# The first weight unit of a two-block kernel: loaded in quarters, split between the input copies, multiplied tile by tile

## The chip, the cores and the metric

One core of one Trainium2 chip. The metric is device microseconds for one execution of the whole program; the time before is the median of three runs.

## The reference

Two transformer blocks on x of 512 tokens and 1024 features, all in float32. What the change touches is the head of the first block:

```
def rmsnorm(x, g):
    xf = x.astype(jnp.float32)
    y = xf * lax.rsqrt(jnp.mean(xf * xf, axis=-1, keepdims=True) + EPS)
    return (y * g.astype(jnp.float32)).astype(x.dtype)
...
        h = rmsnorm(x, pre_mix_g[l])
        z = jnp.einsum('btd,dc->btc', h, w_in[l])
        q_p, f_p, i_p, g_p, gate_b, gate_c, conv_h = jnp.split(z, split_pts, axis=-1)
```

`w_in` has 1024 rows and 3584 columns. Behind it come the recurrent mixer, a gated convolution and a feed-forward block, and the second block with pooling, latent attention and four feed-forward layers. None of that is changed.

## The kernel before

The activations stand transposed: `xT` holds eight tiles of 128 features x 512 tokens. Every matrix product runs as three float32r products (`three`, lines 1183 to 1185 for the line numbers of the profile): each operand is kept as a rounded high part and the remainder, `whi` and `wlo` for weights, `xghi` and `xglo` for the gained x, and `wlo`\*`xghi`, `whi`\*`xglo` and `whi`\*`xghi` are summed in PSUM.

Weights come in units of 256 columns by all eight k tiles (1 MB). There are two slots; unit n uses slot n % 2. For each unit SP issues a transfer into `raw` (line 466, `load`), ACT rounds it into `whi` (`split_hi`, line 721, 128x2048), and DVE, or GpSimd (POOL) in some stages, subtracts to get `wlo` (`split_lo`, line 1767 on DVE, 585 on POOL). The semaphores of a unit count in fours, and PE waits for the fourth. A unit gives two groups of 128 output features; a group is 24 matmuls of 512 columns (eight k tiles, three products) in one bank of the ring of four.

The opening, engine by engine; each engine works through its own list in the order written:

- SP: four transfers of x, then the units 0 and 1 of `w_in`, then the masks and two small constants, then unit 2 once `wlo` of slot 0 is done.
- PE: 32 transposes of x (line 1221) into all eight banks, then `up_unit(0)`: the first group waits tile by tile for `xglo`, then the second group. Then `sum_norm("pre_mix")`, which sums the squares over partitions (lines 1201, 1205, 1207) and waits for the last add, then `turn_vectors` (lines 1229 to 1231), then `up_unit(1)`, and from there unit after unit. The norm's factor R is not needed by the products: it is multiplied in when DVE takes a group out of its bank (line 1895).
- DVE: eight copies of x out of the banks (line 1790), then the whole `split_lo` of unit 0, then eight `xglo` tiles (`xg_lo`, line 1778), then `split_lo` of unit 1, casts of the constants, and the groups as they come.
- ACT: `split_hi` of unit 0, then for each tile `xghi` (`xg_hi`, line 741) and its square (`square`, line 736), then `split_hi` of unit 1, the root of the norm, and `split_hi` of unit 2.
- POOL: `sum_squares` (line 600), six adds into `acc`; the eighth square stays in `sq` and is summed by PE. A square from the fifth on waits for adds, as `sq` has two places.

```
            def sum_squares(name, splits=()):
...
                for k in range(1, ADDS[name] + 1):
                    if k == 4 and splits:
                        split_lo(splits[0], 1)
                    pool.wait_ge(square_ready, DT * j + k + 1)
...
                    nc.gpsimd.tensor_tensor(acc[:, :], a0, tile(sq, k % 2), ALU.add).then_inc(acc_added, 1)
```

Of the kernel before, what the change touches and what calls it, by code (L numbers as in the profile page):

```python
# [5 lines left out]
F32 = mybir.dt.float32  # L6
# [3 lines left out]
ACT = mybir.ActivationFunctionType  # L10
ALU = mybir.AluOpType
AX_X = mybir.AxisListType.X

P = 128
T = 512
D = 1024
DT = D // P
# [3 lines left out]
UC = 256  # L21
# [108 lines left out]
def build(nc, A, out):  # L130
    ctx = ExitStack()
    with ctx:
# [3 lines left out]
        def sem(name):  # L136
            return ctx.enter_context(nc.semaphore(name))
# [139 lines left out]
        first_row_loaded = sem("first_row_loaded")  # L277
        first_turned = sem("first_turned")
        first_gain = sem("first_gain")
        rows_loaded = sem("rows_loaded")  # L280
        ident_loaded = sem("ident_loaded")
        consts_loaded = sem("consts_loaded")
# [119 lines left out]
        def slot(t, n, kt=DT, width=UC):  # L402

            return t[:, n * UNIT:n * UNIT + kt * width].rearrange("p (k c) -> p k c", k=kt)
# [10 lines left out]
        def split_count(n, s):  # L415

            return 2 * (n - s) + 4
# [33 lines left out]
        def _(sp):  # L451
# [5 lines left out]
            def load(n, s, pieces):  # L457

                if not (isinstance(n, int) and n < 2):
                    sp.wait_ge(wlo_ready[s], split_count(n, s) - 4)  # L460
                for dst, src in pieces[:-1]:
                    sp.dma_start(dst, src).then_inc(part_loaded, 16)
                    parts[0] += 16
                if len(pieces) > 1:
                    sp.wait_ge(part_loaded, parts[0])
                sp.dma_start(*pieces[-1]).then_inc(raw_ready[s], 16)
# [3 lines left out]
            for j, part in enumerate([1, 0, 5, 6, 4, 3, 2]):  # L470
                for u in range(2):
                    c0 = part * 512 + u * UC
                    load(2 * j + u, u, [(slot(raw, u), win[:, :, c0:c0 + UC])])
                if j == 0:
                    for dst, name in ((wide_masks, "masks"), (wide_causal, "causal"), (perm, "perm")):
                        sp.dma_start(dst[:, :], A[name]).then_inc(consts_loaded, 16)
# [100 lines left out]
        def _(pool):  # L577
# [3 lines left out]
            def split_lo(n, s):  # L581

                pool.wait_ge(whi_ready[s], split_count(n, s))
                c = slice(s * UNIT, (s + 1) * UNIT)
                nc.gpsimd.tensor_tensor(wlo[:, c], raw[:, c], whi[:, c].bitcast(F32), ALU.subtract  # L585
                                        ).then_inc(wlo_ready[s], 4)

            def sum_squares(name, splits=()):

                j = NORM[name]  # L590
                if j:
                    pool.wait_ge(sums_ready, j)
                for k in range(1, ADDS[name] + 1):
                    if k == 4 and splits:
                        split_lo(splits[0], 1)
                    pool.wait_ge(square_ready, DT * j + k + 1)
                    a0 = sq[:, 0:T] if k == 1 else acc[:, :]
                    if k > 1:
                        pool.wait_ge(acc_added, ADDED[name] + k - 1)
                    nc.gpsimd.tensor_tensor(acc[:, :], a0, tile(sq, k % 2), ALU.add).then_inc(acc_added, 1)  # L600
                if splits:
                    split_lo(splits[1], 1)
# [40 lines left out]

                return [UB[name] + 2 * nk * (i + 1) + 1 for i in range(2)]

            sum_squares("pre_mix")

            pool.wait_ge(decay_vec, 2 + HH * TC)
# [51 lines left out]
        def _(a):  # L701
# [14 lines left out]
            def split_hi(n, s, signal=None, value=None):  # L716

                a.wait_ge(raw_ready[s], (n - s) * 8 + 16)
                if signal is not None:
                    a.wait_ge(signal, value)  # L720
                nc.scalar.activation(whi[:, s * UNIT:(s + 1) * UNIT], raw[:, s * UNIT:(s + 1) * UNIT],  # L721
                                     ACT.Copy).then_inc(whi_ready[s], 4)
# [6 lines left out]
            def square(name, k, t, at=None):  # L729

                after = ADDED[name] + (0 if k < 2 else max(1, k - 2))
                if after > 0:
                    a.wait_ge(acc_added, after)
                if k == 1:
                    last_square_read(name)
                nc.scalar.activation(tile(sq, k % 2), tile(t, k if at is None else at), ACT.Square).then_inc(square_ready, 1)

            def xg_hi(signal, value, t, gain, k, w=None, dst=None):

                a.wait_ge(signal, value)  # L740
                nc.scalar.activation(tile(xghi if dst is None else dst, k), tile(t, k), ACT.Copy,
                                     scale=1.0 if gain is None else col(gain, k if w is None else w)
                                     ).then_inc(xghi_ready, 1)

            split_hi(0, 0)
            a.wait_ge(first_gain, 1)
            for k in range(DT):
                xg_hi(evacuated, k + 1, xT, "pre_mix_g", k)
                square("pre_mix", k, xT)
            split_hi(1, 1)  # L750

            def root(name, dst=None, sums=None):

# [416 lines left out]
        def _(pe):  # L1170
# [20 lines left out]
            def sum_norm(name):  # L1191

                j = NORM[name]
                pe.wait_ge(acc_added, ADDED[name] + ADDS[name])
                if j:
                    pe.wait_ge(rstd_log, j)
                parts = [acc[:, :]] + ([sq[:, T:2 * T]] if ADDS[name] < DT - 1 else [])
                for n, part in enumerate(parts):
                    if n:
                        pe.wait_ge(square_ready, DT * (j + 1))  # L1200
                    m = nc.tensor.matmul(stat[:, :], ones[:, :], part, start=(n == 0), stop=(n == len(parts) - 1))
                m.then_inc(sums_ready, 1)
                if j == 0:
                    for c in range(TC):
                        nc.tensor.matmul(misc[:, c:c + 1], acc[:, c * P:(c + 1) * P], ones[:, 0:1],
                                         start=True, stop=False)
                        m = nc.tensor.matmul(misc[:, c:c + 1], sq[:, T + c * P:T + (c + 1) * P], ones[:, 0:1],
                                             start=False, stop=True)
                    m.then_inc(rcol_sums, 1)
# [16 lines left out]
            def turn_vectors():  # L1226

                pe.wait_ge(rows_loaded, 16 * (len(VECTORS) + 1))
                nc.tensor.transpose(banks[6][:, 0:NVEC], rows[0:NVEC, 0:P], ident[0:NVEC, 0:NVEC])
                nc.tensor.transpose(banks[6][:, P:P + 88], rows[0:88, P:2 * P], ident[0:88, 0:88])  # L1230
                nc.tensor.transpose(banks[6][:, P + 88:P + 132], rows[0:44, 2 * P:3 * P], ident[0:44, 0:44]
                                    ).then_inc(cols_turned, 1)

            def up_unit(n, s, g, xg, order=range(DT)):

                unit_ready(n, s)
                w, wl = slot(whi, s), slot(wlo, s)
                for f in range(2):
                    bank_free(g + f)
                    bank = ring[(2 * s + f) % RING][:, :]  # L1240
                    for pos, k in enumerate(order):
                        if f == 0 and s == 0:
                            pe.wait_ge(xg_ready, XG[xg] + pos + 1)
                        m = three(bank, w[:, k, f * P:(f + 1) * P], wl[:, k, f * P:(f + 1) * P],
                                  tile(xghi, k), tile(xglo, k), pos == 0, pos == DT - 1)
                    m.then_inc(groups_done, 1)
# [39 lines left out]

            g = GB["w_in"]
            pe.wait_ge(ones_ready, 2)
            up_unit(0, 0, g, "w_in")
            sum_norm("pre_mix")  # L1290
            turn_vectors()
            up_unit(1, 1, g + 2, "w_in")
            g += 4
            for n in range(2, 12):
                up_unit(n, n % 2, g, "w_in")
# [466 lines left out]
        def _(v):  # L1762
            def split_lo(n, s):

                v.wait_ge(whi_ready[s], split_count(n, s))
                c = slice(s * UNIT, (s + 1) * UNIT)
                nc.vector.tensor_tensor(wlo[:, c], raw[:, c], whi[:, c].bitcast(F32), ALU.subtract  # L1767
                                        ).then_inc(wlo_ready[s], 4)
# [16 lines left out]

            v.wait_ge(first_turned, 1)
            nc.vector.tensor_copy(cols[:, 0:DT], banks[7][:, 0:DT]).then_inc(first_gain, 1)
            for k in range(DT):
                v.wait_ge(groups_done, k + 1)
                nc.vector.tensor_copy(tile(xT, k), banks[k][:, :]).then_inc(evacuated, 1)  # L1790
            split_lo(0, 0)
            v.wait_ge(first_gain, 1)
            for k in range(DT):
                xg_lo("w_in", k, k, tile(xT, k), "pre_mix_g")
            split_lo(1, 1)
            v.wait_ge(ident_loaded, 16)
            v.wait_ge(consts_loaded, 16 * 3)
            nc.vector.tensor_copy(identb[:, :], ident[:, :])
# [735 lines left out]
```

## Time and profile before

| | |
|---|---|
| median of three runs | 2418.27 us |
| lowest and highest | 2418.26 and 2418.93 us |
| the profiled execution's own time | 2418.04 us |
| its span, first to last instruction | 2416.2 us |
| mean granted TensorE clock | 0.990 |
| PE, DVE, ACT, POOL busy | 97%, 69%, 42%, 37% of the span |

The span is a little shorter than the execution's own time, as it runs from the first to the last instruction. PE is busy nearly throughout, so a wait of another engine matters only where PE stands behind it.
### The profile page before, as it was taken

What the parts mean: (1) busy time and instruction counts of PE and PEld (TensorE: products, weight loads), DVE (VectorE), ACT (ScalarE), POOL (GpSimd) and SP (SyncE); (2) the same over time, 40 slices, a digit from 0 to 9 for tenths busy, and PEclk for the clock granted to TensorE, in tenths of its full rate; (3) what the DMA queues carried; (4) which work ended last, traced back from release to release, by engine and by line L of the source; (5) the groups of instructions that cost most, each with busy time, mean ns of one, the idle gap of its engine ahead of it and who ended that gap; (6) DMA issues with size and microseconds to landing.
All of it is one profiled execution on the core that took longest, in us unless ns stands there. A gap on an engine that the chain in (4) does not pass through costs nothing. (4 is left out here: it accounts for less than half of the span.)

```text
span 2416.2 us, 33623 instructions
## 1 busy us (share of the span) xinstructions
PE 2342.2 (97%) x13500; PEld 2023.8 (84%) x13500; DVE 1678.2 (69%) x1629; ACT 1011.1 (42%) x1258; POOL 899.9 (37%) x460
## 2 busy tenths in 40 slices
PE   7999899999989999999999999999989999999998
PEld 6889678778779999989999879999856668799997
DVE  5788578773289687768687669687776743596874
ACT  4324343342254344554354454344433332453443
POOL 1220322211148256348356228256221201383561
PEclk9999999999999999999999999999999999999999
DMA  4221223222323332323342333332310113233322
GB/s 153 72 81 58 70 72 103 87 99 96 100 66 106 109 122 81 93 73 109 110 129 72 97 105 101 110 123 78 91 46 22 35 52 93 86 96 110 123 84 83
DMA packets 217694, 217.11 MB, mean 90 GB/s; under 512 B 10594, under 2 KB 215009, under 8 KB 217569
## 3 DMA queue, kind: packets, MB, share of 16 engines
q1 hardware_dynamic: 217024, 215.14, 28.0%
q8 instruction: 92, 1.51, 0.3%
q14 instruction: 34, 0.27, 0.0%
q10 hardware_dynamic: 544, 0.20, 0.0%
HBM read 213.22 MB, written 2.10 MB: 89 GB/s over the span
## 5 line engine op out<-in xcount | busy, mean ns | idle before, releaser
L1177 PE MATMUL bank<-Xhi,wlo 128*128 128x256 f32 x1152 | 321.3, 279 | 0.0
L1178 PE MATMUL bank<-Xlo,whi 128*128 128x256 f32 x1152 | 321.2, 279 | 0.0
L1179 PE MATMUL bank<-Xhi,whi 128*128 128x256 f32 x1152 | 321.2, 279 | 0.0
L612 POOL TENSOR_TENSOR sums<-raw 128x512 f32<-128x512 f32 x72 | 145.3, 2018 | 428.2 <-DMA raw<-in_ffn_post_wg_dram 160.9
L908 ACT ACTIVATE whi<-raw 128x2048 fp32r<-128x2048 f32 x72 | 138.2, 1920 | 370.3 <-PE bank L1185 227.5
L721 ACT ACTIVATE whi<-raw 128x2048 fp32r<-128x2048 f32 x82 | 156.5, 1908 | 291.6 <-PE bank L1185 276.5
L1183 PE MATMUL bank<-xghi,wlo 128*128 128x512 f32 x624 | 248.7, 399 | 27.1 <-DVE xglo L1778 21.4
L585 POOL TENSOR_TENSOR wlo<-raw,whi 128x2048 fp32r<-128x2048 f32 x24 | 115.7, 4823 | 350.8 <-ACT whi L721 350.8
L1767 DVE TENSOR_TENSOR wlo<-raw,whi 128x2048 fp32r<-128x2048 f32 x58 | 134.0, 2310 | 160.0 <-ACT whi L721 159.9
L1185 PE MATMUL bank<-xghi,whi 128*128 128x512 f32 x624 | 244.7, 392 | 0.0
L1177 PE MATMUL bank<-Xhi,sxlo 128*128 128x256 f32 x864 | 242.0, 280 | 0.2
L1178 PE MATMUL bank<-Xlo,sxhi 128*128 128x256 f32 x864 | 240.9, 279 | 0.0
L1179 PE MATMUL bank<-Xhi,sxhi 128*128 128x256 f32 x864 | 240.9, 279 | 0.0
L1184 PE MATMUL bank<-xglo,whi 128*128 128x512 f32 x608 | 238.5, 392 | 0.0
L2063 DVE TENSOR_TENSOR wlo<-raw,whi 128x2048 fp32r<-128x2048 f32 x72 | 209.8, 2914 | 31.5 <-ACT whi L908 31.2
L1178 PEld LDWEIGHTS bank<-Xlo,whi 128*128 128x128 f32 x1152 | 216.6, 188 | 0.5
L1177 PEld LDWEIGHTS bank<-Xhi,wlo 128*128 128x128 f32 x1152 | 216.5, 188 | 0.5
L1179 PEld LDWEIGHTS bank<-Xhi,whi 128*128 128x128 f32 x1152 | 216.6, 188 | 0.0
L2156 DVE SCALAR_TENSOR_TENSOR xT<-bank,xT 128x512 f32<-128x512 f32 x128 | 86.3, 686 | 170.9 <-PE bank L1185 170.9
L2066 DVE TENSOR_TENSOR sxlo<-sums,sxhi 128x1536 fp32r<-128x1536 f32 x72 | 176.5, 2451 | 0.0
L1183 PEld LDWEIGHTS bank<-xghi,wlo 128*128 128x128 f32 x624 | 118.3, 190 | 60.4 <-issue 18.1
L613 POOL TENSOR_TENSOR raw<-raw 128x512 f32<-128x512 f32 x72 | 164.5, 2285 | 0.0
(352 smaller groups left out, 6063.5 us busy)
## 6 DMA issues: line engine op xcount, KB each, us to landing
raw<-in_ffn_w_up_dram SPq DMA_DIRECT2D x22, 1024.0 KB, 5.1
raw<-in_ffn_pre_wg_dram SPq DMA_DIRECT2D x22, 1024.0 KB, 5.4
raw<-in_ffn_pre_wu_dram SPq DMA_DIRECT2D x22, 1024.0 KB, 5.4
raw<-in_ffn_post_wg_dram SPq DMA_DIRECT2D x22, 1024.0 KB, 5.4
raw<-in_ffn_post_wu_dram SPq DMA_DIRECT2D x22, 1024.0 KB, 5.4
raw<-in_ffn_pre_wd_dram SPq DMA_DIRECT2D x24, 768.0 KB, 4.4
raw<-in_ffn_post_wd_dram SPq DMA_DIRECT2D x24, 768.0 KB, 4.4
raw<-in_w_in_dram SPq DMA_DIRECT2D x14, 1024.0 KB, 5.0
```

What stands on the lines that cost most here:

```text
L612: nc.gpsimd.tensor_tensor(s1, a21, a22, ALU.add).then_inc(adds_done[h], 1)
L613: nc.gpsimd.tensor_tensor(a21, a11, a21, ALU.subtract).then_inc(adds_done[h], 1)
L721: nc.scalar.activation(whi[:, s * UNIT:(s + 1) * UNIT], raw[:, s * UNIT:(s + 1) * UNIT], ACT.Copy).then_inc(whi_ready[s], 4)
L908: nc.scalar.activation(whi[:, h * UNIT:(h + 1) * UNIT], raw[:, h * UNIT:(h + 1) * UNIT], ACT.Copy).then_inc(whi_ready[h], 2)
L1177: nc.tensor.matmul(bank, wl, x, start=first, stop=False, skip_group_check=True)
L1178: nc.tensor.matmul(bank, w, xl, start=False, stop=False, skip_group_check=True)
L1179: return nc.tensor.matmul(bank, w, x, start=False, stop=last, skip_group_check=True)
L1183: nc.tensor.matmul(bank, wlo_, xhi, start=first, stop=False)
L1184: nc.tensor.matmul(bank, whi_, xlo, start=False, stop=False)
L1185: return nc.tensor.matmul(bank, whi_, xhi, start=False, stop=last)
L2063: nc.vector.tensor_tensor(wlo[:, c], raw[:, c], whi[:, c].bitcast(F32), ALU.subtract).then_inc(wlo_ready[h], 2)
L2066: nc.vector.tensor_tensor(sxlo[h][:, :], sums[h][:, :], sxhi[h][:, :].bitcast(F32), ALU.subtract).then_inc(wlo_ready[h], 2)
```

## The change

Unit 0 of `w_in` comes in four transfers of two k tiles each, with a semaphore each for the first three. ACT rounds it quarter by quarter, the second to fourth quarter ahead of the `xghi` of tiles 2, 4 and 6; only squares 0 and 1 stay among the `xghi` (behind tiles 4 and 5), and squares 2 to 7 follow behind the `split_hi` of unit 1. DVE copies two x tiles, subtracts the first quarter, and then does an `xglo` tile, a copy and, at every second tile, a quarter. Of unit 1's `wlo` DVE does the first half and POOL the second, between the second and the third add of the squares. PE runs unit 0 k by k, both groups' six matmuls at each tile; then it waits for unit 1, runs its first group, then the sums of the norm and the turned vectors, then its second group.

```diff
@@ sync @@
-                    load(2 * j + u, u, [(slot(raw, u), win[:, :, c0:c0 + UC])])
+                    if j == u == 0:
+                        for p in range(4):
+                            part_of = slice(2 * p, 2 * p + 2)
+                            sp.dma_start(slot(raw, 0)[:, part_of, :], win[:, part_of, c0:c0 + UC]
+                                         ).then_inc(first_part[p] if p < 3 else raw_ready[0], 16)
+                    else:
+                        load(2 * j + u, u, [(slot(raw, u), win[:, :, c0:c0 + UC])])
@@ gpsimd @@
-            def sum_squares(name, splits=()):
+            def sum_squares(name, splits=(), between=None):
...
+                    if k == 3 and between:
+                        between()
                     pool.wait_ge(square_ready, DT * j + k + 1)
...
-            sum_squares("pre_mix")
+            def second_half():
+
+                pool.wait_ge(whi_ready[1], split_count(1, 1))
+                c = slice(UNIT + UNIT // 2, 2 * UNIT)
+                nc.gpsimd.tensor_tensor(wlo[:, c], raw[:, c], whi[:, c].bitcast(F32), ALU.subtract
+                                        ).then_inc(wlo_ready[1], 2)
+
+            sum_squares("pre_mix", between=second_half)
@@ scalar @@
-            split_hi(0, 0)
+            def first_weights(p):
+
+                if p < 3:
+                    a.wait_ge(first_part[p], 16)
+                else:
+                    a.wait_ge(raw_ready[0], 16)
+                c = slice(p * 512, (p + 1) * 512)
+                nc.scalar.activation(whi[:, c], raw[:, c], ACT.Copy).then_inc(whi_ready[0], 1)
+
+            first_weights(0)
             a.wait_ge(first_gain, 1)
             for k in range(DT):
+                if k in (2, 4, 6):
+                    first_weights(k // 2)
                 xg_hi(evacuated, k + 1, xT, "pre_mix_g", k)
+                if k in (4, 5):
+                    square("pre_mix", k - 4, xT)
+            split_hi(1, 1)
+            for k in range(2, DT):
                 square("pre_mix", k, xT)
-            split_hi(1, 1)
@@ tensor @@
-            up_unit(0, 0, g, "w_in")
-            sum_norm("pre_mix")
-            turn_vectors()
-            up_unit(1, 1, g + 2, "w_in")
+            for k in range(DT):
+                pe.wait_ge(xg_ready, XG["w_in"] + k + 1)
+                pe.wait_ge(wlo_ready[0], k // 2 + 1)
+                for f in range(2):
+                    if k == 0:
+                        pe.wait_ge(evacuated, f + 1)
+                    m = three(ring[f][:, :], slot(whi, 0)[:, k, f * P:(f + 1) * P], slot(wlo, 0)[:, k, f * P:(f + 1) * P],
+                              tile(xghi, k), tile(xglo, k), k == 0, k == DT - 1)
+                    if k == DT - 1:
+                        m.then_inc(groups_done, 1)
+            unit_ready(1, 1)
+            for f in range(2):
+                bank_free(g + 2 + f)
+                for k in range(DT):
+                    m = three(ring[2 + f][:, :], slot(whi, 1)[:, k, f * P:(f + 1) * P],
+                              slot(wlo, 1)[:, k, f * P:(f + 1) * P], tile(xghi, k), tile(xglo, k), k == 0, k == DT - 1)
+                m.then_inc(groups_done, 1)
+                if f == 0:
+                    sum_norm("pre_mix")
+                    turn_vectors()
@@ vector @@
-            for k in range(DT):
+            def copy_x(k):
+
                 v.wait_ge(groups_done, k + 1)
                 nc.vector.tensor_copy(tile(xT, k), banks[k][:, :]).then_inc(evacuated, 1)
-            split_lo(0, 0)
+
+            def first_weights(p):
+
+                v.wait_ge(whi_ready[0], p + 1)
+                c = slice(p * 512, (p + 1) * 512)
+                nc.vector.tensor_tensor(wlo[:, c], raw[:, c], whi[:, c].bitcast(F32), ALU.subtract
+                                        ).then_inc(wlo_ready[0], 1)
+
+            copy_x(0)
+            copy_x(1)
+            first_weights(0)
             v.wait_ge(first_gain, 1)
             for k in range(DT):
                 xg_lo("w_in", k, k, tile(xT, k), "pre_mix_g")
-            split_lo(1, 1)
+                if k < DT - 2:
+                    copy_x(k + 2)
+                if k in (0, 2, 4):
+                    first_weights(k // 2 + 1)
+            v.wait_ge(whi_ready[1], split_count(1, 1))
+            c = slice(UNIT, UNIT + UNIT // 2)
+            nc.vector.tensor_tensor(wlo[:, c], raw[:, c], whi[:, c].bitcast(F32), ALU.subtract).then_inc(wlo_ready[1], 2)
```

## Rows read from the trace of the kernel before

**Rows 1.** The page: its head, and busy time by engine.

```profile
span 2416.2 us, 33623 instructions
PE 2342.2 (97%) x13500; PEld 2023.8 (84%) x13500; DVE 1678.2 (69%) x1629; ACT 1011.1 (42%) x1258; POOL 899.9 (37%) x460
```

**Rows 2.** Stretches behind unit 1: bounds, length, busy by engine, clock, DMA share, GB/s.

```profile
50.70:90.00 39.30, 39.30 (x191) 33.15 (x190) 28.43 (x35) 21.63 (x12) 5.80 (x2) 1.00 0.24 81
...
210.00:250.00 40.00, 40.00 (x219) 33.20 (x218) 25.19 (x37) 16.76 (x22) 1.29 (x1) 1.00 0.16 52
```

**Rows 3.** The same view in the opening, two stretches of unit 0.

```profile
19.60:23.90 4.30, 4.13 (x10) 2.98 (x11) 4.30 (x5) 3.85 (x8) 3.80 (x3) 0.50 0.67 229
24.20:29.40 5.20, 3.24 (x12) 1.67 (x11) 5.20 (x5) 4.28 (x6) 3.73 (x3) 0.99 0.00 0
```

**Rows 4.** Timeline of PE: start, duration, instruction, idle time before it.

```profile
19.77 0.76 PE L1183 MATMUL bank<-xghi,wlo 128*128 128x512 f32 x1 [8.16 <-DVE xglo L1778]
...
20.76 0.63 PE L1185 MATMUL bank<-xghi,whi 128*128 128x512 f32 x1
21.18 0.63 PE L1183 MATMUL bank<-xghi,wlo 128*128 128x512 f32 x1
...
35.77 1.02 PE L1201 MATMUL bank<-acc,ones 128*128 128x512 f32 x2
...
39.69 0.50 PE L1183 MATMUL bank<-xghi,wlo 128*128 128x512 f32 x1
...
50.71 0.39 PE L1183 MATMUL bank<-xghi,wlo 128*128 128x512 f32 x1
```

**Rows 5.** Timeline of DVE in the opening.

```profile
10.88 4.87 DVE L1790 COPY xT<-bank 128x512 f32<-128x512 f32 x8 [5.26 <-PE bank L1221]
15.68 2.28 DVE L1767 TENSOR_TENSOR wlo<-raw,whi 128x2048 fp32r<-128x2048 f32 x1
17.88 11.55 DVE L1778 SCALAR_TENSOR_TENSOR xglo<-xT,cols,xghi 128x512 fp32r<-128x512 f32 x8
...
41.78 2.29 DVE L1767 TENSOR_TENSOR wlo<-raw,whi 128x2048 fp32r<-128x2048 f32 x1
```

**Rows 6.** By tile (opening) and by line (whole span): duration min/median/max, first and last start.

```profile
L1778 DVE SCALAR_TENSOR_TENSOR xglo<-xT,cols,xghi x8: 737/1770/1775, 17.9 to 28.7; 128x512 fp32r<-128x512 f32 x8
...
L600 POOL TENSOR_TENSOR acc<-acc,sq x62: 1283/1335/2532, 19.8 to 2400.8; 128x512 f32<-128x512 f32 x62
...
L585 POOL TENSOR_TENSOR wlo<-raw,whi x24: 4497/4730/5543, 255.6 to 1936.4; 128x2048 fp32r<-128x2048 f32 x24
```

**Rows 7.** Timeline of POOL in the opening, the six adds.

```profile
16.59 2.49 POOL L600 TENSOR_TENSOR acc<-sq 128x512 f32<-128x512 f32 x1 [15.61 <-ACT sq L736]
19.82 8.39 POOL L600 TENSOR_TENSOR acc<-acc,sq 128x512 f32<-128x512 f32 x5 [0.74 <-ACT sq L736]
```

**Rows 8.** Timeline of ACT in the opening.

```profile
12.33 1.91 ACT L721 ACTIVATE whi<-raw 128x2048 fp32r<-128x2048 f32 x1 [10.31 <-DMA raw<-in_w_in_dram]
14.15 0.71 ACT L741 ACTIVATE xghi<-xT,cols 128x512 fp32r<-128x512 f32 x1
14.76 0.61 ACT L736 ACTIVATE sq<-xT 128x512 f32<-128x512 f32 x1
```

**Rows 9.** Line 466 up to 16 us: the first two weight transfers, issue and landing.

```profile
L466 SPq DMA_DIRECT2D raw<-in_w_in_dram x2: 650/1116/1582, 2.6 to 3.3; - x2
...
DMA to landing us min/median/max: 9.6/10.8/11.9
```

**Rows 10.** PE around a later idle stretch: two stretches, and the matmul that ended it.

```profile
1393.80:1396.40 2.60, 0.00 (x0) 0.00 (x0) 2.51 (x5) 2.60 (x4) 0.00 (x0) 1.00 0.81 269
1396.40:1399.80 3.40, 2.86 (x7) 2.31 (x8) 3.40 (x5) 1.96 (x3) 0.00 (x0) 0.50 0.31 105
...
1396.94 0.77 PE L1183 MATMUL bank<-Xhi,wlo 128*128 128x512 f32 x1 [3.18 <-DVE work L2324]
```

More of the change, by code:

```diff
@@ L279, in build @@
         first_gain = sem("first_gain")
+        first_part = [sem(f"first_part{p}") for p in range(3)]
         rows_loaded = sem("rows_loaded")
```

## The prediction

> **What bounds the kernel now.** I began with the head of the page: TensorE is busy for 2342.2 of 2416.2 us, so time falls only where PE is idle or slow, or does less [rows 1]. The change touches the opening, so the second view was the busy time by stretch. From 50.70 us, where unit 2 starts, PE is busy for all of 39.30 us, and further on for all of 40.00 us, at full clock [rows 2]: behind 50.7 us it runs without a break through its first stage, and whatever starts unit 2 earlier moves the rest by as much. The waits must therefore stand ahead of it, and they do: at 19.60 to 23.90 us PE works at clock 0.50, and at 24.20 to 29.40 us it is busy for 3.24 of 5.20 us while DVE is busy throughout [rows 3].
>
> PE in order of time gives the mile-stones [rows 4]: unit 0 starts at 19.77 us after an idle 8.16 us that the first `xglo` tile ended; the norm's sums start at 35.77, unit 1 at 39.69, unit 2 at 50.71. So the sums with the turned vectors take 39.69 - 35.77 = 3.92 us, and a unit of 48 matmuls takes 50.71 - 39.69 = 11.02 us, 0.23 us each at full clock. At clock 0.50 the step is 21.18 - 20.76 = 0.42 us. Unit 0 took 16.0 us, 5 us more than a dense unit. Together with the idle 8.16 us that is the 13 us which could be had at most.
>
> DVE tells why [rows 5]. It copies eight x tiles (10.88 us on, 4.87 us, 0.61 each), then subtracts for all of unit 0's weights (15.68, 2.28 us), and only then makes eight `xglo` tiles in 11.55 us. One `xglo` takes 737 ns undisturbed and 1770 ns in the median [rows 6]: its long ones lie beside GpSimd's adds of squares, whose five later ones take 8.39 us [rows 7]. The Trainium skill, SBUF — State Buffer, section "Who interferes with whom", says that a VectorE operation with two SBUF inputs and a GpSimd operation that reads SBUF block each other outright, the later one waiting for the earlier. The trace agrees with its 737 against 1770 ns.
>
> **The change, part by part.** *Transfers.* Unit 0's megabyte comes in four. Today ACT gets it at 12.33 us [rows 8]; the two first weight transfers land 9.6 and 11.9 us after issues at 2.6 and 3.3 us, so at 12.2 and 15.2 [rows 9]. No row shows a quarter. It lands at the earliest a good 2 us before the whole (the second megabyte followed the first by 3 us, so 0.75 us for a quarter: 9.9, 10.7, 11.4, 12.2 us), at the latest all at 12.2. I take the former, as the bytes are queued in the same order. DVE needs the first at 12.1 us; the latter would cost 0.9 us. SP issues three more; an issue takes 0.65 to 1.58 us [rows 9], and what is behind them, unit 1's weights (needed at 24 us instead of 27) and the masks, has over 5 us of slack. I cost them at nothing.
>
> *DVE's order.* Two copies from 10.88 us, then quarters and `xglo` tiles among the other copies. Eight copies at 0.61, eight `xglo` at 0.66 (737 ns less the 0.08 by which starts overlap) and four quarters: a quarter is bounded by 2.28/4 = 0.57 and by a 512-wide two-input operation, 0.74; I take 0.60, as its rate is the long one's. Sum 4.9 + 5.3 + 2.4 = 12.6, so 23.5 us. Two waits come in. ACT is now in a ping-pong with DVE: its Copy of the third and fourth quarter (a 0.6 us operation, as `sq` of 0.61 [rows 8]) stands behind an `xghi` and, for the fourth, behind the two squares, which costs DVE about 0.7 us; and GpSimd's one add that falls here (squares 0 and 1) holds DVE for about 0.8. So the last `xglo` ends at 25.0 us against 29.43 today (17.88 + 11.55).
>
> *PE's k order.* Unit 0 now does six matmuls per tile. The first tile is there at 13.4 us (12.17 + 0.6 + 0.66), so the clock's start-up lies in time that PE waits out anyway, and what ends the unit is the last tiles: the sixth `xglo` ends near 22.9, three tiles of six matmuls at 0.23 behind it are 4.2 us, so the unit ends at 27.2 instead of 35.77. That is 8.5 us won, so far.
>
> *Unit 1's subtraction, and what is late next.* ACT's `whi` of unit 1 stays behind the last `xghi`: copy 7 ends at 23.5, `xghi` at 24.3, `whi` (1.91 us) at 26.1. DVE's half is 1.2 us, to 27.3. GpSimd's half is placed behind its second add, and that add needs square 2, which ACT does only after `whi`, at 26.6. The add meets DVE's half and waits for it, then takes 1.29: to 28.5. GpSimd's half of 1024 columns lies between one 512-wide add, 1.28, and half of the slowest 2048-wide subtraction, 2.77 [rows 6]; I take 2.3, half of the quick ones (4497 ns) with its own start-up, to 30.9 us. PE waits for both halves, so unit 1 starts at 30.9, after 3.7 us of idleness. The Trainium skill, Perfetto Trace Analysis, section "Optimizing Scalar/DVE Operations", warns that moving work from VectorE to GpSimd might not help because they share a port. By that rule the split is no gain; with the whole subtraction left on DVE the sum would be 26.1 + 2.3 = 28.4 us for the start of unit 1.
>
> *The clock.* A stretch of 2.60 us without any PE work, within an idle 3.18 us, was followed by 3.40 us at clock 0.50 [rows 10]. I take the same here. In those 3.4 us eight matmuls at 0.42 fit in place of fifteen at 0.23, so seven times 0.23 or 1.6 us are lost, and the first half of unit 1 (24 matmuls, 5.5 us) takes 7.2: to 38.1 us. Below nothing the cost can't be; the upper end is a clock that stays low for all 24, 24 x 0.19 = 4.6 us.
>
> *The sums in the middle.* They wait for GpSimd's adds, of which four are queued behind its half. At 1.28 to 1.34 each with 0.1 between [rows 6] they end at 36.4, ahead of 38.1, so they cost nothing; without that cover, every us by which they pass 38.1 counts in full. Sums and vectors then take 3.92 us (to 42.0), the other half of unit 1 5.5: unit 2 starts at 47.5 instead of 50.71. Its own weights: DVE's `wlo` ended at 41.78 + 2.29 = 44.07, 8.3 us after the sums started [rows 5]; now 9.4 us lie between, so it is in time by 1.1 us, and the chain through the roots is covered too.
>
> **The sum.** 50.71 - 47.5 = 3.2 us off the profiled execution's 2418.04 us, whose span of 2416.2 has 1.8 us around it; the median of the three runs is 0.2 us above it. From the median: 2415.1 us. Of 13 us in reach, the start of unit 2 gets a quarter, because unit 1's `wlo` and a cold clock take the place of unit 0's waits.
>
> **The rivals.** *The clock stays up, or GpSimd is quicker.* If an idle stretch of 3.7 us leaves the clock alone, the first half ends at 36.4, just as the adds do: unit 2 at 45.9, 2413.5 us. If GpSimd and DVE also overlapped freely, 0.6 us more: 2412.9. For it speaks only that no row has this very pattern; against it the row after 3.18 us [rows 10]. Chance 0.21, and about half of it, 0.12, passes the 0.2% mark (4.8 us, about what a measurement of this kernel can tell from no change).
>
> *Late at the front, or given back.* Quarters that land together cost 0.9; GpSimd's half at 2.77 costs 0.5; a low clock for longer than 3.4 us up to 3 more; or a later wait takes the gain up. Then 2416 to 2418.2. Against giving back: PE is dense behind 50.7 [rows 2]. Chance 0.13. That the change doesn't do what it says is part of it: with all quarters landing at 12.2 us, unit 0 is still interleaved, but DVE's list starts with a wait.
>
> *Slower: GpSimd becomes the bound of the opening.* The sums of the norm stand in the middle of unit 1, behind four adds and half a subtraction. If each of those adds takes the 2.49 us that the first one took today [rows 7] and the half takes 2.77, the sums start at 28.5 + 2.8 + 10.0 + 0.6 = 41.9 and unit 2 at 51.3, 0.6 us later than today: 2418.9. It decides from 41.3 us on, 4.9 us later than I have the adds; if the half costs what a whole one does (4.5 us), it is 2420.6. For it: all adds in today's opening are slow. Against: they are slow beside DVE's two-input work, and DVE has none left after 27.3 us. Chance 0.06, with 0.03 past the mark.
>
> **How the numbers follow.** The forecast, a gain of 2 to 4.2 us, has 0.60. The likeliest case gives 2415.1. The range leaves out the outermost of either side: 2412.9 (clock up and free overlap) to 2418.0 (nearly all given back). Faster by over 0.2% takes the 0.12 of the first rival; slower 0.03; within 0.2% the rest, 0.85.
>
> **What would show it.** The last `xglo` near 25 us and unit 0's last matmul near 27; an idle PE of 3 to 4 us ended by `wlo` of GpSimd; half clock for some 3.4 us behind it; the adds done before the first half of unit 1; unit 2 at 47 to 48 us and everything behind it unchanged but earlier. Wrong would be: no idle stretch before unit 1, the sums waiting on GpSimd, or a new PE wait behind unit 2.

## The result, and the profile after

The changed kernel took 2415.06 us (median of 20 runs, 2412.49 to 2418.3) against 2418.57 us before (20 runs, 2416.77 to 2419.93). The ratio is 0.9986, with a 95% interval of 0.998 to 0.9993: a gain of 3.5 us. The interval leaves out 1, so it is a gain, but it is below the 4.8 us (0.2%) that the prediction took for its mark. The profiled execution took 2413.54 us. Of its page, the lines that answer to [rows 1]:

```profile
span 2411.8 us, 33639 instructions
PE 2341.6 (97%) x13500; PEld 2023.7 (84%) x13500; DVE 1675.0 (69%) x1632; ACT 1012.6 (42%) x1261; POOL 899.5 (37%) x461
```

The span is 4.4 us shorter, and PE's busy time fell by 0.6 us only: most of the gain is idle time of PE. Its timeline in the opening (start, duration, instruction, idle time ahead of it) answers to [rows 4]:

```profile
13.29 0.50 PE L1213 MATMUL bank<-xghi,wlo 128*128 128x512 f32 x1 [1.93 <-DVE xglo L1824]
...
30.74 0.79 PE L1213 MATMUL bank<-xghi,wlo 128*128 128x512 f32 x1 [3.50 <-POOL wlo L659]
...
37.87 1.02 PE L1231 MATMUL bank<-acc,ones 128*128 128x512 f32 x2
...
47.38 0.39 PE L1213 MATMUL bank<-xghi,wlo 128*128 128x512 f32 x1
```

Unit 0 starts at 13.29 us in place of 19.77. It ends at 30.74 - 3.50 = 27.24 us, where before it ended with the sums' start at 35.77. Then PE is idle for 3.50 us, which it was not before unit 1, until GpSimd's half of `wlo` is there. Unit 2 starts at 47.38 us, 3.33 us earlier than the 50.71 of before. The last wait ahead of unit 1 is explained by POOL's timeline, which answers to [rows 7]:

```profile
20.27 1.29 POOL L609 TENSOR_TENSOR acc<-sq 128x512 f32<-128x512 f32 x1 [19.29 <-ACT sq L752]
...
26.54 1.85 POOL L609 TENSOR_TENSOR acc<-acc,sq 128x512 f32<-128x512 f32 x1 [4.97 <-ACT sq L752]
28.35 2.33 POOL L659 TENSOR_TENSOR wlo<-raw,whi 128x1024 fp32r<-128x1024 f32 x1
30.66 5.82 POOL L609 TENSOR_TENSOR acc<-acc,sq 128x512 f32<-128x512 f32 x4
```

POOL idles for 4.97 us for square 2, and its half of the subtraction stands behind the add of that square. DVE's timeline answers to [rows 5]:

```profile
11.84 0.68 DVE L1843 TENSOR_TENSOR wlo<-raw,whi 128x512 fp32r<-128x512 f32 x1
...
23.30 1.62 DVE L1824 SCALAR_TENSOR_TENSOR xglo<-xT,cols,xghi 128x512 fp32r<-128x512 f32 x2
26.05 1.22 DVE L1858 TENSOR_TENSOR wlo<-raw,whi 128x1024 fp32r<-128x1024 f32 x1 [1.12 <-ACT whi L737]
27.19 1.28 DVE L1861 CAST identb<-ident 128x128 bf16<-128x128 f32 x1
28.39 2.38 DVE L1862 CAST causal<-wide_causal 128x128 bf16<-128x128 f32 x1
...
43.88 2.29 DVE L1813 TENSOR_TENSOR wlo<-raw,whi 128x2048 fp32r<-128x2048 f32 x1
```

DVE's own half is done at 27.27 us, when PE runs dry; what keeps PE waiting behind that is GpSimd's half alone. `xglo` no longer meets GpSimd's adds: its eight take 734 to 751 ns, against a median of 1770 [rows 6]. The clock stands in the busy time by stretch (bounds, length, busy PE, PEld, DVE, ACT, POOL, clock, DMA share, GB/s), as in [rows 3] and, for the last two lines, [rows 10]:

```profile
27.20:30.70 3.50, 0.05 (x1) 0.00 (x0) 3.50 (x4) 0.63 (x1) 3.50 (x3) 0.99 0.00 0
30.70:34.00 3.30, 3.26 (x8) 2.58 (x9) 1.78 (x2) 0.99 (x2) 3.01 (x3) 0.50 0.64 203
34.00:37.80 3.80, 3.80 (x18) 3.15 (x17) 0.00 (x0) 2.19 (x3) 2.33 (x2) 0.99 0.30 104
...
1390.60:1393.80 3.20, 0.03 (x1) 0.01 (x1) 3.11 (x6) 3.20 (x4) 0.00 (x0) 1.00 0.92 288
1393.80:1397.20 3.40, 3.38 (x15) 2.76 (x16) 3.40 (x4) 1.45 (x3) 0.00 (x0) 1.00 0.12 39
```

Behind the idle 3.50 us stand 3.30 us at clock 0.50, with 8 matmuls in them; then 18 in the next 3.80 us. Near 1390 us it went otherwise: there the clock fell before [rows 10], and in this execution it did not. That is where the 1.1 us came from by which the span fell beyond the opening's 3.3: the matmul that started at 1385.03 us before starts 3.14 us earlier in the change (1381.89), the one at 1405.10 us starts 4.43 us earlier (1400.67). By the rows, 3.40 us at half clock hold 7 or 8 matmuls in place of 15, which is some 1.6 us.

The clock was also low at the start of unit 0: from 13.60 to 17.00 us its matmuls start 0.42 us apart. That cost nothing, as PE caught up and then waited 0.88 us for the sixth tile.

### The profile page after: what moved, and what is told of

It reads as the page before. It is cut to its first block and busy times, and to the rows that moved or that the text cites. A ratio compares the mean times of both kernels' runs of the same rounds, so it can differ in the third digit from the quotient of the medians.

```text
span 2411.8 us, 33639 instructions
## 1 busy us (share of the span) xinstructions
PE 2341.6 (97%) x13500; PEld 2023.7 (84%) x13500; DVE 1675.0 (69%) x1632; ACT 1012.6 (42%) x1261; POOL 899.5 (37%) x461
```

## Experiments

Where unit 2 starts in a run's profile tells what the opening cost it. The opening itself does not start alike: DVE's first copy of x waits for transposes, whose speed differs between executions (last section). So the table gives that start too, and the distance from it to unit 2 in us. The medians follow it only loosely, as the runs of one kernel spread over 2 to 6 us. Ratios are against the kernel before on the same chip. Their intervals are 0.1 to 0.2% wide; only those of "sums first" and of the last row lie wholly apart from the change's [0.998, 0.9993]. The other variants are compared with the change by their profiles, one execution each; their medians alone don't settle a difference.

| kernel | first copy | unit 2 | distance | median |
|---|---|---|---|---|
| before | 10.88 | 50.71 | 39.8 | 2418.57 |
| the change | 10.64 | 47.38 | 36.7 | 2415.06 |
| all of unit 1's `wlo` on DVE | 10.89 | 45.64 | 34.8 | 2412.54 |
| 14 matmuls in the idle stretch | 10.91 | 48.09 | 37.2 | 2413.47 |
| one transfer | 9.88 | 48.60 | 38.7 | 2416.79 |
| order on PE alone | 10.34 | 47.05 | 36.7 | 2414.01 |
| sums first | 9.69 | 53.91 | 44.2 | 2421.75 |
| group by group | 9.95 | 46.38 | 36.4 | 2412.75 |
| all on DVE, filler near 1390 us | 10.97 | 45.72 | 34.8 | 2412.29 |
| all on DVE, square 2 earlier | 10.23 | 43.54 | 33.3 | 2410.61 |

**Is GpSimd's half what makes unit 1 late?** All of unit 1's `wlo` stays on DVE:

```
-            sum_squares("pre_mix", between=second_half)
+            sum_squares("pre_mix")
...
-            c = slice(UNIT, UNIT + UNIT // 2)
-            nc.vector.tensor_tensor(wlo[:, c], raw[:, c], whi[:, c].bitcast(F32), ALU.subtract).then_inc(wlo_ready[1], 2)
+            split_lo(1, 1)
```

> The changed kernel, but all of unit 1's wlo subtracted on DVE in one instruction, none on GpSimd. My theory (GpSimd's half, and the cold clock behind the idle stretch that it makes, are what is late): wlo of unit 1 is done at 28.4 us instead of 30.7, PE idles 1.2 us instead of 3.5 ahead of unit 1, no stretch at half clock follows, the first group runs from 28.4 to 33.9, the last add ends near 35.4 and the sums wait for it, and unit 2 starts near 44.8 us instead of 47.4; the median some 2.6 us under that of the change, near 2412.5. Rival one (DVE is the bound of the opening, so the split is needed): wlo of unit 1 is later than 30.7 us and unit 2 starts at 47.4 us or later, 2415 or more. Rival two (the gain of the change comes from elsewhere in the program): unit 2 moves by 2.6 us but the time does not.

Measured: 2412.54 us, ratio 0.9977 [0.9968, 0.9987], 2.5 us below the change's median. PE's timeline, and the add list in POOL's:

```profile
28.65 0.50 PE L1213 MATMUL bank<-xghi,wlo 128*128 128x512 f32 x1 [1.15 <-DVE wlo L1813]
...
36.05 1.13 PE L1231 MATMUL bank<-acc,ones 128*128 128x512 f32 x2 [1.66 <-POOL acc L609]
```

```profile
26.80 9.20 POOL L609 TENSOR_TENSOR acc<-acc,sq 128x512 f32<-128x512 f32 x5 [4.97 <-ACT sq L752]
```

Unit 1 starts at 28.65 us, 2.1 us earlier, and the idle 1.15 us are followed by full clock. But now PE runs through the first group so early that the sums wait 1.66 us for the adds: the next wait in the queue takes its part. Unit 2 starts at 45.64 us, 1.7 us earlier than in the change, and by the distance 2.0 us. So, by these two profiles, the half on GpSimd cost the change about 2 us in the opening.

**What does the half clock cost?** Fourteen matmuls whose result nobody reads fill PE's idle time ahead of unit 1:

```
+            pe.wait_ge(evacuated, DT)
+            for k in range(14):
+                nc.tensor.matmul(banks[7][:, :], slot(whi, 0)[:, k % DT, 0:P], tile(xghi, k % DT), start=True, stop=True)
             unit_ready(1, 1)
```

> The changed kernel with 14 matmuls added on PE between unit 0 and unit 1, into a bank that nobody reads, so that PE works through the idle stretch of 3.5 us. My theory (the idle stretch costs a half clock behind it): the clock stays at 1.00, the first group of unit 1 takes 5.5 us instead of 7.1, ends at 36.3, the sums start at 36.5 when the last add is done, and unit 2 starts near 46.0 us instead of 47.4; median near 2413.6, and the runs lie closer together than those of the change. Rival one (the half clock is covered by the adds anyway): unit 2 at 47.4 us and 2415. Rival two (the 14 matmuls push unit 1 back, or the clock falls whatever PE does there): unit 2 later than 47.4 us.

Measured: 2413.47 us (2412.59 to 2417.28), ratio 0.998 [0.9971, 0.9989]. The profiled execution was the slowest of them, 2417.28 us. Its stretches, columns as above:

```profile
27.60:31.00 3.40, 3.06 (x14) 2.20 (x12) 3.40 (x2) 0.63 (x1) 3.40 (x2) 1.00 0.00 0
31.00:36.90 5.90, 5.74 (x24) 4.43 (x24) 1.83 (x2) 2.69 (x4) 5.42 (x5) 1.00 0.53 178
36.90:41.00 4.10, 4.10 (x24) 2.96 (x24) 0.00 (x0) 2.17 (x5) 0.00 (x0) 1.00 0.00 0
...
41.80:45.20 3.40, 3.40 (x10) 2.62 (x9) 3.29 (x3) 1.11 (x1) 0.00 (x0) 0.51 0.00 0
```

With the idle stretch filled, the first group of unit 1 and a short wait behind it take 5.8 us (36.90 - 31.09) at clock 1.00 in place of 7.1 (37.87 - 30.74): here the half clock did not come where the idle stretch had been. But in this execution the clock fell later instead, behind the sums, and unit 2 started at 48.09 us, not at the expected 46.0: that is the sign of the second rival. That the idle stretch brings the fall at its place is supported (the change and the kernel with one transfer, idle for 3.50 and 3.53 us, both have it), but this profile does not show that filling it saves the fall. The median fell by 1.6 us, which is the prediction's price of the cold clock; the overlap of the intervals leaves that figure loose.

**Are the four transfers worth anything?** One transfer of the whole unit; ACT and DVE still work by quarters:

```
-                        for p in range(4):
-                            part_of = slice(2 * p, 2 * p + 2)
-                            sp.dma_start(slot(raw, 0)[:, part_of, :], win[:, part_of, c0:c0 + UC]
-                                         ).then_inc(first_part[p] if p < 3 else raw_ready[0], 16)
+                        sp.dma_start(slot(raw, 0), win[:, :, c0:c0 + UC]).then_inc(raw_ready[0], 16)
```

> The changed kernel with unit 0's weights in one transfer again; ACT and DVE still work by quarters. My theory (the quartered transfer only lets DVE's list start without a wait): the first quarter of whi is done at 12.9 us instead of 10.3, DVE waits for it about 1.0 us, later waits for ACT take up about half of that, and unit 2 starts 0.5 to 1.0 us later than in the change, at 48.0 to 48.4 us; median 2415.6 to 2416. Rival one (the early landing is the heart of the change): unit 2 later by the full 2.4 us of the landing, near 49.8 us, 2417.5. Rival two (nothing): unit 2 at 47.4 us.

Measured: 2416.79 us, ratio 0.9991 [0.9982, 1.0], 1.7 us above the change's median. DVE's timeline and then PE's:

```profile
12.87 0.69 DVE L1837 TENSOR_TENSOR wlo<-raw,whi 128x512 fp32r<-128x512 f32 x1 [1.70 <-ACT whi L762]
```

```profile
31.89 0.50 PE L1207 MATMUL bank<-xghi,wlo 128*128 128x512 f32 x1 [3.53 <-POOL wlo L656]
...
48.60 0.39 PE L1207 MATMUL bank<-xghi,wlo 128*128 128x512 f32 x1
```

DVE's first quarter starts at 12.87 us instead of 11.84, and unit 2 at 48.60 instead of 47.38. I had expected 0.5 to 1.0 us, thinking that the wait before unit 1 would absorb a part. It did not: PE's idle time there is 3.53 us against 3.50, since ACT's `whi` of unit 1, the square and GpSimd's half all moved with the late start. Here the transfer sets the start of DVE's list, whenever the first copy comes (9.88 us in this run). With four transfers the first copy sets it, and in the profiles of such kernels the first quarter starts between 10.90 us (sums first) and 12.18 us (filler near 1390 us). Against 12.87 us the four transfers are thus worth 0.7 to 2.0 us at the front, depending on the execution; the 1.2 us against the profiled change and the 1.7 us of the medians both lie in that range.

**How much is the order on PE alone?** The kernel before, with nothing but the change's order of PE: unit 0 tile by tile and the sums between the two groups of unit 1.

```
-            up_unit(0, 0, g, "w_in")
-            sum_norm("pre_mix")
-            turn_vectors()
-            up_unit(1, 1, g + 2, "w_in")
+            for k in range(DT):
+                pe.wait_ge(xg_ready, XG["w_in"] + k + 1)
+                pe.wait_ge(wlo_ready[0], 4)
+                for f in range(2):
...
+            unit_ready(1, 1)
+            for f in range(2):
...
+                if f == 0:
+                    sum_norm("pre_mix")
+                    turn_vectors()
```

> The kernel before with nothing but the change's order on PE: unit 0 tile by tile, and the sums of the norm between the two groups of unit 1. Transfers, ACT, DVE and GpSimd as before. My theory (what the change wins is PE's waiting in unit 0, and most of that is won by the order on PE alone, while the earlier weights are given back to GpSimd's half): unit 0's last tile at 29.4 us, its last matmul at 30.8, unit 1 from 31.7 us, its first group to 37.2, sums to 41.1, unit 2 at 46.6 us, 0.8 us earlier than in the change and 4.1 earlier than before; median near 2414.3. Rival one (the interleaving of copies, weights and tiles is what gives the gain): unit 2 at 50 us or later, 2418. Rival two (the sums in the middle cost something that the change hides): unit 2 between 48 and 50 us.

Measured: 2414.01 us, ratio 0.9984 [0.9975, 0.9993]. PE's timeline:

```profile
32.09 0.39 PE L1183 MATMUL bank<-xghi,wlo 128*128 128x512 f32 x1
...
37.54 1.02 PE L1201 MATMUL bank<-acc,ones 128*128 128x512 f32 x2
...
47.05 0.39 PE L1183 MATMUL bank<-xghi,wlo 128*128 128x512 f32 x1
```

Unit 1 starts 1.35 us later than in the change, yet with no idle stretch ahead and no half clock behind, and the sums come at the same time (37.54 against 37.87). The distance is the same, 36.7 us. The order on PE alone brings as much as the whole change: the four transfers, DVE's interleaving and the split, as they stand together, add nothing to it that these runs show. Of its two parts it is the tile by tile order that wins here: unit 0 ends at 32.09 us in place of 35.77, 3.68 us earlier, and unit 2 starts 3.66 us earlier. The place of the sums can't have mattered in this run, as GpSimd's last add was done at 27.68 us and unit 1's `wlo` at 31.10, both ahead of unit 0's end.

**Which part of the order does the change need?** First the sums and turned vectors back ahead of unit 1, the rest of the change kept:

```
+            sum_norm("pre_mix")
+            turn_vectors()
             unit_ready(1, 1)
...
-                if f == 0:
-                    sum_norm("pre_mix")
-                    turn_vectors()
```

> The changed kernel with the sums of the norm and the turned vectors put back ahead of unit 1. My theory (with the squares moved behind unit 1's whi and GpSimd's half put between the adds, the last add ends near 36.5 us, and only the first group of unit 1 covers that): PE idles from 27.3 to 36.5 us, the sums end at 40.4, unit 1 takes 11.0 us and unit 2 starts at 51.4 us or, with the half clock behind the longer idle stretch, up to 2 us later; 4 to 6 us behind the change, median 2419 to 2421, slower than before. Rival (the place of the sums is a side matter): unit 2 within 1 us of the change's 47.4 us.

Measured: 2421.75 us, ratio 1.0015 [1.0006, 1.0024]: slower than before. PE's timeline and the stretch ahead of the sums:

```profile
35.50 2.07 PE L1231 MATMUL bank<-acc,ones 128*128 128x512 f32 x2 [9.24 <-POOL acc L609]
```

```profile
26.30:35.40 9.10, 0.00 (x0) 0.00 (x0) 5.22 (x4) 3.20 (x5) 8.67 (x6) 0.64 0.36 115
35.50:41.20 5.70, 5.70 (x23) 3.52 (x23) 0.00 (x0) 2.08 (x4) 0.00 (x0) 0.69 0.01 3
41.30:46.00 4.70, 4.70 (x15) 3.70 (x15) 4.13 (x6) 1.93 (x2) 0.00 (x0) 0.64 0.00 0
```

Nearly all that unit 0 won is waited out for GpSimd's adds (9.24 us), and the clock is low for the sums and the start of unit 1. Unit 2 starts at 53.91 us, 6.5 us later than in the change, and by the distance 7.5. With its late adds, the change needs the sums in the middle: without that it loses.

Then unit 0 back to group by group, the rest of the change kept:

```
-            for k in range(DT):
-                pe.wait_ge(xg_ready, XG["w_in"] + k + 1)
-                pe.wait_ge(wlo_ready[0], k // 2 + 1)
-                for f in range(2):
-                    if k == 0:
-                        pe.wait_ge(evacuated, f + 1)
+            for f in range(2):
+                pe.wait_ge(evacuated, f + 1)
+                for k in range(DT):
+                    if f == 0:
+                        pe.wait_ge(xg_ready, XG["w_in"] + k + 1)
+                        pe.wait_ge(wlo_ready[0], k // 2 + 1)
```

> The changed kernel with unit 0 on PE group by group, as before: the first group waits for the tiles, the second runs dense behind it. My theory (behind unit 0 PE waits for GpSimd's half until 30.7 us anyway, so the tile by tile order wins nothing here): unit 0 ends near 31.1 us, just as the half is done, so the idle stretch and the half clock are gone, the first group of unit 1 ends at 36.7, the sums end at 40.6 and unit 2 starts near 46.1 us, 1.3 us earlier than in the change; median near 2413.7. Rival (the order on PE is what the change wins by): unit 0 ends later by the 5.5 us of a group and unit 2 with it, at 50 us or later, 2418.

Measured: 2412.75 us, ratio 0.998 [0.9971, 0.9989]. The stretches:

```profile
26.00:31.40 5.40, 5.40 (x25) 4.49 (x24) 5.40 (x4) 0.95 (x3) 5.32 (x3) 1.00 0.03 4
31.50:36.80 5.30, 5.30 (x25) 4.40 (x24) 0.36 (x1) 3.03 (x4) 4.10 (x3) 1.00 0.57 195
```

PE goes from unit 0 into unit 1 at 31.43 us without a gap: the second group of unit 0 covers GpSimd's half (done at 30.07 us), and no half clock follows there. The clock is low earlier instead: 0.54 from 22.10 to 25.70 us, behind an idle 2.21 us inside unit 0. Unit 2 starts at 46.38 us, 1.0 us earlier than in the change; 0.7 of that is the earlier start, and the distances, 36.4 and 36.7 us, hardly differ; the median, 2.3 us lower, lies within the overlap of the intervals. So in the change the tile by tile order of unit 0 wins nothing: it only moves PE's waiting from unit 0 to a place ahead of unit 1. Whether it wins again when all of unit 1's `wlo` is on DVE was not run.

**A better version?** The first experiment, with square 2 done by ACT ahead of unit 1's `whi`, so that GpSimd's adds start earlier:

```
-                if k in (4, 5):
+                if k in (4, 5, 6):
...
-            for k in range(2, DT):
+            for k in range(3, DT):
```

> As the run with unit 1's wlo whole on DVE, and square 2 taken out of the queue behind unit 1's whi: ACT does it behind the xghi of tile 6, where it waits for DVE anyway. My theory (in that run the sums waited 1.7 us for adds, because the second add met DVE's long subtraction): the second add is done by 24 us, at a cost of up to 0.8 us to DVE's tiles, the last add ends near 34.9, the sums start within 0.5 us of the end of the first group, and unit 2 starts near 44.4 us, 1.2 us earlier than without it; median near 2411.5. Rival (the add costs DVE as much as it saves): unit 2 at 45.5 us or later, 2412.5 or more.

Measured: 2410.61 us (2408.64 to 2412.83, 6 runs), ratio 0.9967 [0.9955, 0.9979], the fastest of all. PE's timeline:

```profile
27.98 0.50 PE L1213 MATMUL bank<-xghi,wlo 128*128 128x512 f32 x1 [0.81 <-DVE wlo L1813]
...
33.95 1.12 PE L1231 MATMUL bank<-acc,ones 128*128 128x512 f32 x2 [0.23 <-POOL acc L609]
...
43.54 0.39 PE L1213 MATMUL bank<-xghi,wlo 128*128 128x512 f32 x1
```

The sums' wait shrank from 1.66 to 0.23 us, unit 1's from 1.15 to 0.81. By the distance, unit 2 comes 1.4 us earlier than in the first experiment, 3.4 earlier than in the change and 6.5 earlier than before; the median is 4.5 us below the change's.

**Where does the spread of the runs come from?** The first experiment again, with 26 transposes whose result nobody reads in the idle stretch near 1390 us:

```
+            for k in range(26):
+                nc.tensor.transpose(banks[7][:, 0:P], ident[:, :], ident[:, :])
             pe.wait_ge(evacuated, GB["kv"] + 4)
```

> As the run with unit 1's wlo whole on DVE, and 26 small transposes of the identity, whose result nobody reads, on PE in the idle stretch of 3.2 us that stands near 1390 us in every profile. My theory (the spread of the runs comes from this stretch and the one near 1756 us: behind them the clock falls in some executions and not in others, for 1.5 us or more): no half clock behind 1390 us, the fastest run as without it (2411.5), the slow end of the runs about 1.5 us lower (2413.3 instead of 2414.8), median 0 to 1 us lower. Rival (the spread comes from elsewhere): the same spread.

Measured: 2412.29 us (2411.22 to 2413.02, 9 runs), ratio 0.9973 [0.9963, 0.9983], against 2412.54 (2411.46 to 2414.8) without them. The stretch behind the filled one:

```profile
1391.70:1395.00 3.30, 3.07 (x16) 2.40 (x15) 3.30 (x5) 2.16 (x3) 0.00 (x0) 1.00 0.39 134
```

The clock stayed up, the slow end of the runs came down by 1.8 us and the median by 0.25. That fits a clock that falls there in some executions and not in others, but nine runs that differ by this little don't settle it, and the profiles of the change and of the first experiment have full clock there without the filler. The cause of the spread stays open.

## Why the prediction was right, and where it was not

- **The sum.** Forecast 2415.1, measured 2415.06 us; unit 2 at 47.5, measured 47.38. The agreement to 0.04 us is luck: the runs spread over 5.8 us, and the profiled execution took 2413.54, where the first rival stood, but by what happened near 1390 us and not in the opening.
- **The transfers.** ACT began the first quarter at 9.67 us (forecast 9.9), and the last of the four landed 7.9 us after its issue at 4.2, at 12.1 (12.2).
- **DVE's order.** The last `xglo` ends at 23.30 + 1.62 = 24.92 us (forecast 25.0). DVE started 0.24 us earlier (11.84 us for the first quarter, 12.08 in the sum), so the list itself was a little longer than forecast.
- **The end of unit 0** came at 27.24 us (27.2). The 8.5 us won there rest on DVE's order and on the tile by tile order of PE. For the end of unit 0 that holds; as a gain, PE's part does not. With group by group unit 0 ends 4.2 us later, at 31.4 us, and unit 2 starts no later (46.38), because GpSimd's half keeps unit 1 waiting until 30.7 us anyway. And the change's order on PE, put alone into the kernel before, reaches the same distance with DVE's old list (36.7 us). The books of the change, by its own rows: 8.5 us won at unit 0, 3.5 lost to the idle stretch, 1.6 to the clock, which leaves 3.4; 3.33 is measured.
- **Unit 1's halves.** DVE's ends at 27.27 us (27.3), GpSimd's took 2.33 us (2.3) and ended at 30.68 (30.9), PE idled 3.50 us (3.7). The Trainium skill, Perfetto Trace Analysis, section "Optimizing Scalar/DVE Operations", has it that such a move from VectorE to GpSimd need not help; by that the prediction had put unit 1 at 28.4 us with the subtraction left on DVE. The first experiment agrees, with 28.65 us. What made the half late in this trace was mainly its length, 2.33 us against DVE's 1.22, and its place behind the add of square 2, which ended at 28.39 us. That add took 1.85 us beside DVE's half, against 1.29 for the add before it.
- **The clock.** 3.30 us at 0.50 and a first group of 7.1 us (3.4 and 7.2). That the idle stretch brings it is supported and not shown: with the stretch filled the clock stayed up there, but in the one execution profiled it fell 11 us later (0.51 from 41.80 to 45.20 us).
- **The sums in the middle** cost nothing: adds done at 30.66 + 5.82 = 36.48 us (36.4), sums at 37.87. The cover is thin, 1.4 us, and it is there because the first group ran late and at half clock: the first experiment took that away and found the sums waiting 1.66 us.
- **Unit 2's weights** were ready at 43.88 + 2.29 = 46.17 us, 1.2 us ahead (1.1).
- **Late landing.** The prediction gave 0.9 us for quarters that land together. In the third experiment DVE's first quarter started at 12.87 us, 0.8 later than the 12.08 of the sum, and unit 2 came 1.2 us later than in a profile whose list had started 0.24 us ahead of the sum. So the size holds for the first copy of [rows 5]; with an earlier one it is more, and my later thought that a part would be absorbed was wrong.
- **The rivals.** The slower one, GpSimd as the bound, did not come: its adds took 5.82 us for four, not 2.49 each. What adds cost that nothing covers is shown by the fifth experiment, 2421.75 us. The first rival's condition, an idle stretch that leaves the clock alone, failed ahead of unit 1 but held near 1390 us, where the prediction had taken the fall from [rows 10] for fixed. That step, "everything behind it unchanged but earlier", missed by 1.1 us in the profiled execution.
- **Not foreseen:** the casts of DVE that now stand beside GpSimd's half. They cost no time here, as nobody waits for them.

## What to carry to other kernels

An end of a stage that comes 8 us earlier is worth what the next stage can start on: before counting it, follow every engine that feeds the next stage, and place the work whose inputs are late (here a norm's sums) behind work that is ready. A slower engine should not get half of a subtraction that the matmuls wait for, if its half ends later than the whole would on the faster engine (30.68 us against 28.59 here). An idle stretch can cost twice, as the clock may be low behind it (3.50 us idle, then 3.30 us at 0.50), though it was not low behind each one.

## What had not been expected of the hardware

**Casts beside GpSimd.** Before, the cast of `identb` (128x128) took 0.21 us; DVE's timeline of before:

```profile
31.55 0.21 DVE L1798 CAST identb<-ident 128x128 bf16<-128x128 f32 x1
```

In the change the same cast, at 27.19 us, took 1.28 us and the one of `causal` 2.38 us, ending as GpSimd's instructions end (28.39 and 30.68 us). The Trainium skill, SBUF — State Buffer, section "Who interferes with whom", says that copies and casts, though they read one operand, can enter modes that take the ports shared with GpSimd, and then one blocks the other. The trace agrees with its 0.21 against 1.28 and 2.38 us.

**The transposes in the first microseconds.** The 32 transposes of x, by line (duration min/median/max in ns, first and last start), in the change and in the fifth experiment:

```profile
L1251 PE MATMUL bank<-ident,fkb x32: 272/421/474, 5.3 to 11.1; 128*128 128x128 f32 x32
```

```profile
L1251 PE MATMUL bank<-ident,fkb x32: 272/273/474, 5.3 to 10.1; 128*128 128x128 f32 x32
```

The same instructions on the same data end 1.0 us apart: in one execution more of them are of the quick kind (273 ns in the median against 421). The granted clock is shown as 1.00 in both, so what makes them quick or slow stays open. The profiles of before, the change and the experiments have DVE's first copy between 9.69 and 10.97 us. So a microsecond between the openings of two single profiles is not an effect by itself.

**Where the clock falls.** Behind idle stretches of nearly the same length it fell in one execution and not in another: ahead of unit 0 PE idled 1.93 us in the change, 1.92 in the run with the filler near 1390 us, and 1.92 with square 2 earlier; the first matmuls behind it are 0.42 us apart in the first two and 0.23 in the third. In the second experiment the clock fell at 41.8 us (0.51), although PE is shown busy for all of the stretch before it, 4.10 of 4.10 us from 36.90 to 41.00; that stretch holds the sums and the small matmuls of the turned vectors. In the change itself it stayed up there. What decides is open.
